# Pairs of neighbouring ring slots loaded by one transfer, and one key slot mapped earlier

### Which function is being tuned?

```python
proj = rms_norm(h, norm_gain) @ w_in          # q, k, v, z of both branches, index q/k/w, two gates
o_sb = stick_breaking_attention(q_sb, k_sb, v_sb)              # 8 heads of 128, strictly causal
o_sa = indexed_sparse_attention(q_sa, k_sa, v_sa, q_ix, k_ix, w_ix)  # top 128 keys, softmax, ALiBi
y_sb = (o_sb * silu(z_sb)) @ w_branch_sb
y_sa = (o_sa * silu(z_sa)) @ w_branch_sa
mixed = sigmoid(g_sb) * y_sb + sigmoid(g_sa) * y_sa
h = h + mixed @ w_out
return rms_norm(h, final_norm_gain)
```

### What does the change do?

From the second branch's queries (`q_sa`) on, and except for the last six slots, two slots that follow each other in the stream and lie in neighbouring homes (0 and 1, 2 and 3, ... 8 and 9) are loaded by one transfer of 2 MB. It is issued when both homes are free, and its completion counts on the first home's semaphore, for which the readers of both slots wait. The host lays the two slots side by side, so that each partition reads one row of 16 KB. This makes 34 pairs of 68 slots. Besides, in the first scores' last step the key slot stands ahead of the one dense slot that came before it.

```diff
--- before.py
+++ after.py
@@ -56,11 +56,19 @@
 FIRST_K = (1, 2)
 
 
+def first_of(k, s):
+
+
+    return FIRST_K[k] if s == 0 else 0 if (k, s) == (0, 7) else 1
+
+
+
+
 SPLIT = 3
 SPLIT_AFTER = {3: 0, 5: 1, 7: 2}
 for k in range(2):
     for s in range(8):
-        first = 1 if s else FIRST_K[k]
+        first = first_of(k, s)
         STREAM += WITH_K[k][s][:first] + [(("k_sb", "k_sa")[k], s)] + WITH_K[k][s][first:]
     if k == 0:
         STREAM += [("q_sa", s) for s in range(8)]
@@ -93,6 +101,18 @@
         FREED += [(kind, count)] * len(homes)
     SLOT_OF.append(SLOT_OF[n])
     FREED.append(("used", n + 1))
+
+
+
+BOTH = [(i, i + 1) for i in range(0, RAW_RING - 1, 2)] + [LATE_HOMES] * (len(LATE_HOMES) == 2)
+PAIRED = [n for n in range(AT["q_sa", 0], len(AT) - 6) if (SLOT_OF[n], SLOT_OF[n + 1]) in BOTH]
+LANDED, landings = [], [0] * (HALVES_HOME + 1)
+for n in range(len(AT)):
+    if n - 1 in PAIRED:
+        LANDED.append(LANDED[n - 1])
+        continue
+    landings[SLOT_OF[n]] += 1
+    LANDED.append((SLOT_OF[n], landings[SLOT_OF[n]]))
 WSLOT = {k: n for n, k in enumerate([k for k in AT if k[0] != "kix"])}
 
 SEEN = [P * (i + 1) for i in range(QT)]
@@ -282,7 +302,8 @@
 
     def arrived(eng, key):
         n = AT[key]
-        eng.wait_ge(slot_loaded[SLOT_OF[n]], 16 * SLOT_OF[:n + 1].count(SLOT_OF[n]))
+        home, count = LANDED[n]
+        eng.wait_ge(slot_loaded[home], 16 * count)
         return slot(n)
 
     def by_query(b):
@@ -318,7 +339,9 @@
                     sp.dma_start(xs[:, s, :], x_all[s]).then_inc(x_loaded[s], 16)
                     continue
                 n = AT[stage, s]
-                kind, count = FREED[n]
+                if n - 1 in PAIRED:
+                    continue
+                kind, count = FREED[n + 1 if n in PAIRED else n]
                 if kind == "used":
                     sp.wait_ge(slot_used, count)
                 elif kind == "scores":
@@ -327,6 +350,10 @@
                     sp.wait_ge(au_done, count)
                 if stage == "kix":
                     dst, src = slot(n)[:, 0:KIXW], w_kix
+                elif n in PAIRED:
+                    home, w = SLOT_OF[n], WSLOT[stage, s]
+                    dst = (raw[:, home:home + 2, :] if home < RAW_RING else late[:, :, :]).rearrange("p a n -> p (a n)")
+                    src = weights[w:w + 2].rearrange("a p n -> (a p n)").rearrange("(p n) -> p n", p=P)
                 else:
                     dst, src = slot(n), weights[WSLOT[stage, s]]
                     if len(dst.shape) == 3:
@@ -1115,12 +1142,12 @@
                             pe.wait_ge(sb_v, 10)
                         dense_slots(keys[FIRST_K[k] + 1:])
                     else:
-                        dense_slots(keys[:1])
+                        dense_slots(keys[:first_of(k, s)])
                         map_queries(s, key)
                         score_step(2 * s - 2, key)
                         score_step(2 * s - 1, key)
                         turn_maps(s, key)
-                        dense_slots(keys[1:])
+                        dense_slots(keys[first_of(k, s):])
                     if s == 5 and key == "k_sb":
                         turn("z_sb")
                     if s == 2 and key == "k_sa":
@@ -1217,6 +1244,9 @@
         if stage in TURNED:
             part = part.reshape(2, P, 4, 2, HD).transpose(0, 1, 3, 2, 4).reshape(2, P, UNIT)
         weights[n] = part.transpose(1, 0, 2).reshape(P, SLOT)
+    for n in PAIRED:
+        first = WSLOT[list(AT)[n]]
+        weights[first:first + 2] = weights[first:first + 2].transpose(1, 0, 2).reshape(2, P, SLOT)
     x = np.asarray(inputs["x"])[0]
     of_kix = w[:, kix:kix + IDX_DIM + IDX_HEADS].reshape(KT, P, IDX_DIM + IDX_HEADS).transpose(1, 0, 2)
     shared = {
```

### Where does the old version spend its time?

How to read it: one execution, slowest core, us unless ns; L and a number is a source line. 1 busy time by engine, 2 the same in 40 slices (tenths; PEclk the granted TensorE clock), 3 DMA queues, 4 the chain that set the end, 5 groups by cost and what they waited for, 6 DMA issues and landing times.

```text
span 460.5 us, 6627 instructions; the slowest of 8 cores (456.2 to 460.5 us)
## 1 busy us (share of the span) xinstructions
PE 431.3 (94%) x2576; PEld 243.7 (53%) x2576; DVE 84.8 (18%) x150; ACT 116.9 (25%) x188; POOL 4.5 (1%) x14
## 2 busy tenths in 40 slices
PE   3789889999999999999999999999999999999963
PEld 3634355555545334555555556878677787633310
DVE  1413020202001657850101021001000000011003
ACT  3800322222213643223232405221211212101002
POOL 3000000000000000000000000000000000000000
PEclk9999999999999999999999999999999999999997
DMA  7999999999999999999999999999999999999981
GB/s 214 323 343 349 339 342 342 332 333 337 342 339 344 348 342 310 346 334 344 341 344 344 339 329 340 340 340 339 318 288 322 351 339 342 338 311 337 348 278 49
DMA packets 23005, 149.46 MB, mean 325 GB/s; under 512 B 2624, under 2 KB 2624, under 8 KB 5824
## 3 DMA queue, kind: packets, MB, share of 16 engines
q1 hardware_dynamic: 22544, 148.78, 96.0%
q10 hardware_dynamic: 432, 0.27, 0.2%
HBM read 148.51 MB, written 0.52 MB: 324 GB/s over the span
## 4 chain that ended last, share of the span: by engine, by line
PE 77%; DMA 16%; SPq 3%; ACT 2%; DVE 1%; issue 1%; DVEq 0%; ACTq 0%
PE banks L872 72%; DMA fgain<-fgain_in 6%; DMA raw<-weights 5%; DMA raw<-w_kix 4%; PE banks L947 3%; SPq L334 2%; PE banks L966 1%; SPq L318 1%; PE banks L910 0%; ACT p_sa L480 0%; DVE acc L723 0%; DVE h L786 0%; ACT L568 0%; DVE raw L693 0%; PE banks L1058 0%
## 5 line engine op out<-in xcount | busy, mean ns | idle before, releaser
L872 PE MATMUL banks<-raw,ut 128*64 128x512 f32 (+1 forms) x592 | 131.2, 578 | 2.4 <-DMA raw<-weights 1.3
L872 PEld LDWEIGHTS banks<-raw,ut 128*64 128x64 f32 x592 | 39.0, 136 | 67.4 <-issue 66.2
L872 PE MATMUL banks<-xt,qp 128*128 128x512 f32 (+3 forms) x256 | 73.5, 440 | 0.0
L872 PEld LDWEIGHTS banks<-xt,qp 128*128 128x128 f32 x256 | 42.2, 190 | 31.6 <-issue 22.3
L488 ACT ACTIVATE au<-banks,gain 128x512 f32<-128x512 f32 x32 | 20.7, 685 | 92.1 <-PE banks L872 92.1
L410 ACT ACTIVATE qp<-banks,gain 128x512 f32<-128x512 f32 x32 | 20.3, 684 | 63.4 <-PE banks L947 63.4
L422 ACT ACTIVATE mapped<-banks 128x512 f32<-128x512 f32 x32 | 19.1, 597 | 59.9 <-PE banks L872 59.9
L872 PEld LDWEIGHTS banks<-raw,au 128*64 128x64 f32 x480 | 27.2, 137 | 9.1 <-issue 9.1
L872 PE MATMUL banks<-raw,q 128*64 128x256 f32 x256 | 30.4, 379 | 1.2 <-DMA raw<-weights 1.2
L872 PE MATMUL banks<-raw,au 128*64 128x128 f32 x480 | 29.0, 273 | 0.3 <-ACT au L488 0.3
L872 PEld LDWEIGHTS banks<-raw,q 128*64 128x64 f32 x256 | 18.8, 137 | 17.1 <-issue 10.5
(11 more groups left out here) (169 smaller groups left out, 351.7 us busy)
## 6 DMA issues: line engine op xcount, KB each, us to landing
raw<-weights SPq DMA_DIRECT2D x126, 1024.0 KB, 25.0
xs<-x_all SPq DMA_DIRECT2D x4, 1024.0 KB, 12.9
late<-weights SPq DMA_DIRECT2D x4, 1024.0 KB, 13.7
xs<-weights SPq DMA_DIRECT2D x4, 1024.0 KB, 14.5
late_halves<-weights SPq DMA_DIRECT2D x2, 1024.0 KB, 18.5
raw<-w_kix SPq DMA_DIRECT2D x1, 640.0 KB, 20.7
xres<-x_res SPq DMA_DIRECT2D x1, 512.0 KB, 5.6
fgain<-fgain_in SPq DMA_DIRECT2D x2, 256.0 KB, 27.0
```

The lines of the kernel that those rows point to most:

```text
L872: return nc.tensor.matmul(out, a, b, start=start, stop=stop, skip_group_check=True)
```

### How long did it take before?

| what | value |
|---|---|
| time, median of 3 runs | 462.96 us (462.93 to 464.26) |
| profiled execution, its own time | 462.03 us |
| span of the slowest core in it | 460.5 us (cores 456.2 to 460.5) |
| TensorE busy | 431.3 us, 94% |
| DMA | 149.46 MB, mean 325 GB/s |
| slot loads into the main ring | 126 of 1024 KB, median 25.0 us from issue to landing |
| mean granted TensorE clock of the slowest core | 0.994 |

### What was predicted before the run?

TensorE and DMA were both taken as bound between 150 and 310 us, the end as set by transfers. The sum was 463.0 + 2.0 (lost slack) - 0.5 (rate gain) = 464.5 us, range 459 to 468.5.

### What happened to the run time?

New time over old: 1.0056, so slower.

The changed kernel takes 465.62 us (median of 8 runs, 464.93 to 466.86) against 464.1 us for the kernel before in the same session (median of 8 runs: two took 535.5 and 536.4 us, the other six 462.93 to 464.26); the ratio is 1.0056, with a 95% interval of 1.0038 to 1.0074. It is slower by about 2.6 us.

A forecast was written before the change was run, and what follows sets the result against it.

The forecast's parts named there:

- the late issue of pairs in the value steps: At 320 to 340 us, holding back a free slot half the time shortens the queue by 1 to 2 us.
- The moved key slot: In the first scores' last step, the reordered key slot adds no work: 0.
- TensorE's wait for a first slot: At 220 to 240 us, with loads landing in 28.1 us, TensorE likely waits 0 to 2 us for first slots.
- The sum: Whole kernel: 463.0 + 2.0 - 0.5 = 464.5 us.
- The rate: Weight stream: little sign that rows of 16 KB raise its rate; gain put at 0 to 1 us.
- The strongest way to the faster side: Fewer rows and completions for 68 MB speed the stream until TensorE's 4 us idle is used: 458.5 us; chance faster 0.31.

### Why was the prediction right, and where a step of it was off?

The forecast was 464.5 us, slower by 1.5 us, with a range of 459 to 468.5; measured were 465.62 us, slower by about 2.6 us.

- **Main cause: the late issue of pairs in the value steps; named rightly, by the profiles sized too small.** A pair (two slots of 1 MB in neighbouring homes, the buffers of the ring) is issued only when its second home is free. The prediction said that this would make an already short queue shorter, by 1 to 2 us. The DMA share between 300 and 350 us fell from 0.985 to 0.915 on the mean of eight cores, 3.5 us more idle transfer time, while TensorE was busy for all of the 50 us; behind 400 us TensorE then waited 6.0 us for the last weights, where it had waited 3.4 us, and the 2.6 us between are as much as the measured loss. With each pair loaded by two 1 MB transfers again, but still issued late, the share was 0.936 and the time rose by 0.31% (0.12 to 0.50), about 1.4 us, which lies within the 1 to 2 us. But the value steps of that kernel begin 1.4 us earlier than before, and its wait behind 400 us is 2.4 us longer, so its loss behind that point may be larger than the time shows. With only the pairs whose homes are freed in the value steps or later the time rose by 0.63% (0.38 to 0.88); with only the others it stayed (1.0006, 0.9983 to 1.0029). So the loss lies with the pairs of the value steps, and the late issue is what a run shows to make at least a part of it. The prediction took a home to be held back "half of the time"; it did not look at the order in which homes come free. At 325 us the value steps free two homes and then none for 5 us, and a pair that spans two steps waits all of that: one home that the kernel before refilled at 327.5 us was refilled with its neighbour one step later, and nothing was issued for 7.5 us.
- **The moved key slot: put at 0, and this step was off.** It adds no work, but it takes out a wait. In the kernel before, TensorE waits 1.1 us for ScalarE between 100 and 130 us, on all eight cores; in the changed kernel and in the four timed variants, which all have the moved slot, that wait is gone. Where no first slot is waited for, the value steps begin earlier for it: at 270.1 us with the late issue in 1 MB transfers and at 270.5 us with the value steps' pairs alone, against 271.5 us before. It was not run alone, so what it is worth at the end is not shown.
- **TensorE's wait for a first slot: came as said, 0 to 2 us.** TensorE waits 0.4 to 1.4 us on six of the eight cores of the changed kernel, 0.8 us on the mean of the eight, and its value steps begin at 271.6 us, where they began before. So this wait uses up what the moved slot brought. With single transfers whose first reader waits for both, and the moved slot, the time did not move (0.9996, 0.9979 to 1.0014). That shows the sum of the two to be about nothing, and neither of them alone.
- **The sum: near in part by luck.** It has 2.0 us for the late issue and the wait together, without saying how much is whose. By the profiles the late issue is the larger one (2.4 to 2.6 us more waiting at the end), and the wait is offset by a saving that the sum does not have.
- **The rate: right, nearly nothing.** The prediction allowed 0 to 1 us of gain for larger rows. Between 130 and 270 us the stream went from 339.8 to 341.3 GB/s, worth 0.6 us, and with the 21 pairs freed before the value steps alone nothing was gained (339.3 GB/s). The strongest way to the faster side, that half the rows and completions would set transfer time free, did not come: 4,352 rows and 544 completions are gone and the rate is nearly what it was. The Trainium skill's "HBM Reference", section "Specifications (TRN2)", states about 358 GB/s for a core when both of a pair stream; the means of this case, 339 to 341 GB/s with either size, lie 5% below that. The Trainium skill's "DMA: Bandwidth & Descriptors", section "Measured", has 341 GB/s for 1 MB and 425 GB/s for 16 MB, for a core whose pair's other core is idle. A gain from 1 to 2 MB of that kind does not show here, with many transfers queued on eight cores.
- **Open.** The late issue in 1 MB transfers cost 0.31%, all of the change 0.56%, and the intervals overlap (0.12 to 0.50, 0.38 to 0.74). Two candidates for the rest have something against them. The first is the wait for a first slot: the value steps of the changed kernel begin 1.5 us later than those of the kernel with the late issue alone, and the wait behind 400 us is nearly the same (6.0 and 5.8 us). But the value steps' pairs alone have no such wait, begin early too (270.5 us), and cost 0.63%. The second is the 2 MB transfer in the value steps: between 350 and 400 us the stream runs at 336.5 and 337.9 GB/s in the two kernels that have it, and at 340.3 to 341.8 GB/s in the other four, which is 0.6 us over 50 us. But with both waits and only 1 MB transfers the same window ran at 337 to 338 GB/s, on another chip, where no time can be compared. On yet another chip the two quickest executions with the late issue alone (467.75 and 469.00 us) were not slower than the kernel before's (469.55 and 470.17 us), so the size of the loss elsewhere is open as well.

### What carries over to other kernels?

Merging two loads ties the release of two buffers together, so look for the stage in which the queue is shortest (lowest DMA share, shortest time to landing) and in which order it frees its buffers; a pair whose two buffers are freed on either side of a long step is held back for that step (here 5 us). An idle transfer engine ahead of an end that the stream sets is paid for there: 3.5 us more idle time between 300 and 350 us came out as 2.6 us more waiting for the last weights. When a change carries a second small edit, measure that edit alone: here it took out 1.1 us of waiting, about as much as the larger edit added in the same place, and no run tells the two apart. Where the transfer engines are busy all the time with a long queue (a share of 1.00 and 28 us to landing here), transfers of 2 MB instead of 1 MB bring next to no rate.

### What did the hardware show that was not expected?

The profile counts a row of 16 KB as one packet. The packets of the changed kernel, and of its weight queue, from the profile:

```profile
DMA packets 18109, 149.46 MB, mean 322 GB/s; under 512 B 2080, under 2 KB 2080, under 8 KB 5280
...
q1 hardware_dynamic: 17648, 148.77, 95.3%
```

The kernel before had 22,544 packets in that queue. The difference of 4,896 is 34 pairs times 128 rows, plus 34 times 16 small packets under 512 B (2,624 before, 2,080 now), 16 for each transfer that was merged away. Between 130 and 270 us the rate rose with this by no more than 1.5 GB/s of 340.
